# Up projection of a two-layer decoder step: the first pair of weight tiles as eight plain block products

## What was changed

The first pair of tiles in each layer is made by eight plain block products, four result blocks of two products each, accumulated in PSUM. Its operands are the blocks themselves: B11 (held in x11) and B21 (x21) are split tile by tile, each quarter as soon as it is shifted, and TensorE waits for each quarter; x12 and x22 are split whole (x12 in T3's place until that is formed). The weight sums of the first pair fall away. The activation sums T1, T2, T4 and T3, which the second pair needs, are formed and split after the four blocks. ScalarE reads the four results of the first pair from PSUM with the ReLU; VectorE reads none of them. The first pair's hidden sums stand behind T4's split in VectorE's order, and the third pair's A21, A12 and A22 are loaded behind them. The core of the diff (in the list of ScalarE's new order the removed lines are left out):

```diff
-            return 7 * g + pos - 11
+            return 4 if (g, pos) == (1, 5) else 7 * g + pos - 11
...
-            for w in (A11, A21, A22, A12):
+            for w in (A11, A21, A12, A22):
...
+            FIRST_POS = [A_POS[w] for w in (A11, A21, A12, A22)]
+            SCALED = ((0, 0, x11), (0, KH, x21), (1, 0, x12), (1, KH, x22))
+            XS_T1, XS_T2, XS_T3, XS_T4 = 11, 12, 13, 14
...
+                    def spill_first():
+                        sp.wait_ge(*past(h_done, 4))
+                        spill(0, D_P3, sp7[:, I_B22, :])
+                        spill(0, D_P1, sp7[:, I_B11, :])
+                        spill(0, D_P2, sp7[:, I_B21, :])
+                        sp.wait_ge(*past(x_t, 4))
+                        load_ring(2, A11)
+                        sp.wait_ge(*past(h_t, 1))
+                        spill(0, D_P7, sp7[:, I_T3, :])
+                        sp.wait_ge(*past(h_t, 2))
+                        spill(0, D_P5, sp7[:, I_T1, :])
+                        sp.wait_ge(*past(h_t, 3))
+                        spill(0, D_P6, sp7[:, I_T2, :])
+                        sp.wait_ge(*past(h_t, 4))
+                        spill(0, D_P4, sp7[:, I_T4, :])
...
+                    load_up(sp, layer, 1, A22)
                     for d in range(2, KT8):
                         sp.dma_start(xs[:, d, :], x[:, d, :]).then_inc(x_rest_st, 16)
                     for g in range(GROUPS):
                         load_ring(g + 1, A12)
-                        if g:
+                        if g == 0:
+                            spill_first()
+                            load_ring(2, A21)
+                            continue
...
+                    def tile_upper(i):
+                        act.wait_ge(*past(x_shifted, i + 1))
+                        act.activation(ohi[(O_B11, O_B21)[i // 4]][:, i % 4, :], SCALED[i // 4][2][:, i % 4, :],
+                                       ACT.Copy).then_inc(x_hi, 1)
+
+                    def x_upper(pos, src, shifted, sums):
+                        act.wait_ge(*past(x_smp, 1))
+                        act.wait_ge(*past(x_shifted, shifted))
+                        if sums:
+                            act.wait_ge(*past(x_t, sums))
+                        act.activation(ohi[pos][:], src[:], ACT.Copy).then_inc(x_hi, 1)
+
+                    def first_squared(a, bank, mm, done):
+
+                        act.wait_ge(*past(u_mm, mm))
+                        act.wait_ge(*past(x_smp, 1))
+                        act.wait_ge(*past(x_first_st, 32))
+                        act.activation(two(a), dbank(bank), ACT.Relu).then_inc(done, 1)
+                        act.wait_ge(*past(done, 1))
+                        act.activation(a, a, ACT.Square).then_inc(h_done, 1)
...
+                    for pos in FIRST_POS:
                         up_hi(0, pos)
                     for i in range(8):
                         shift(i)
+                        tile_upper(i)
                     for i in range(8, 12):
                         shift(i)
+                    x_upper(O_T3, x12, 12, 0)
+                    first_squared(sp7[:, I_B11, :], 0, 2, r11_done)
                     for i in range(12, 16):
                         shift(i)
+                    x_upper(O_B22, x22, 16, 0)
+                    act.wait_ge(*past(x_rest_st, 16 * (KT8 - 2)))
+                    first_squared(sp7[:, I_B21, :], 1, 3, r21_done)
+                    for pos in HI_TURN[0:3]:
+                        up_hi(1, pos)
+                    first_squared(b12[:], 2, 6, r12_done)
+                    for pos in HI_TURN[3:7]:
+                        up_hi(1, pos)
+                    x_upper(O_T1, o32[O_T1], 16, 1)
+                    first_squared(sp7[:, I_B22, :], 0, 7, r22_done)
+                    x_upper(O_T2, o32[O_T2], 16, 2)
+                    copy1(1)
+                    copy5(1)
+                    x_upper(O_T3, o32[O_T3], 16, 4)
+                    x_upper(O_T4, o32[O_T4], 16, 4)
+                    copy_u2(1)
...
+                                if ready is not None and q == 0:
+                                    pe.wait_ge(*past(x_hi, ready + k))
+                                    pe.wait_ge(*past(x_lo, ready + k))
...
+                    for w, pos, to, fresh in ((A11, O_B11, 0, True), (A21, O_B11, 1, True), (A12, O_B21, 0, False),
+                                              (A22, O_B21, 1, False), (A11, O_T3, 2, True), (A21, O_T3, 0, True),
+                                              (A12, O_B22, 2, False), (A22, O_B22, 0, False)):
+                        s = ring(0, A_POS[w])
+                        pe.wait_ge(*past(u_whi, hi_count(0, A_POS[w])))
+                        pe.wait_ge(*past(u_wlo, lo_count(0, A_POS[w])))
+                        if (w, pos) == (A21, O_T3):
+                            pe.wait_ge(*past(r11_done, 1))
+                        if pos in (O_T3, O_B22):
+                            pe.wait_ge(*past(x_hi, 9 + (pos == O_B22)))
+                            pe.wait_ge(*past(x_lo, 9 + (pos == O_B22)))
+                        ins = product(pair[to], rhi[s], rlo[s], ohi[pos], olo[pos], slice(0, P), fresh,
+                                      {O_B11: 1, O_B21: 5, O_T3: None, O_B22: None}[pos])
+                        if (w, pos) != (A11, O_B11):
+                            ins.then_inc(u_mm, 1)
...
+                    def tile_lower(i):
+                        pos = (O_B11, O_B21)[i // 4]
+                        dve.wait_ge(*past(x_hi, i + 1))
+                        dve.tensor_tensor(olo[pos][:, i % 4, :], SCALED[i // 4][2][:, i % 4, :], ohi[pos][:, i % 4, :],
+                                          ALU.subtract).then_inc(x_lo, 1)
+
+                    def x_lower(pos, src, ready):
+                        dve.wait_ge(*past(x_hi, ready))
+                        dve.tensor_tensor(olo[pos][:], src[:], ohi[pos][:], ALU.subtract).then_inc(x_lo, 1)
 
                     def x_sum(dst, a, b):
...
-                    weight_sums(0)
-                    for i in range(8):
+                    for i in range(4):
                         scaled(i)
+                    for i in range(4):
+                        tile_lower(i)
+                        scaled(4 + i)
+                    for i in range(4):
+                        scaled(8 + i)
+                        tile_lower(4 + i)
                     samples()
-                    dve.wait_ge(*past(x_shifted, 8))
-                    dve.wait_ge(*past(x_smp, 1))
-                    x_sum(o32[O_T1], x12, o32[O_B11])
-                    x_lower(O_B11)
-                    for i in range(8, 12):
-                        scaled(i)
-                    dve.wait_ge(*past(x_shifted, 12))
-                    dve.wait_ge(*past(x_t, 1))
-                    x_sum(o32[O_T2], o32[O_B22], o32[O_T1])
-                    x_lower(O_T1)
+                    x_lower(O_T3, x12, 9)
                     for i in range(12, 16):
                         scaled(i)
+                    x_lower(O_B22, x22, 10)
+                    weight_sums(1)
                     dve.wait_ge(*past(x_shifted, 16))
+                    dve.wait_ge(*past(x_smp, 1))
+                    x_sum(o32[O_T1], x12, x11)
+                    dve.wait_ge(*past(x_t, 1))
+                    x_sum(o32[O_T2], x22, o32[O_T1])
+                    x_lower(O_T1, o32[O_T1], XS_T1)
                     dve.wait_ge(*past(x_t, 2))
-                    x_sum(o32[O_T4], o32[O_B21], o32[O_T2])
-                    x_lower(O_T2)
-                    x_sum(o32[O_T3], o32[O_B22], x12)
-                    x_lower(O_B22)
-                    x_lower(O_T3)
-                    x_lower(O_B21)
-                    read12(0)
-                    x_lower(O_T4)
-                    read22(0)
-                    weight_sums(1)
-                    read11(0)
+                    x_sum(o32[O_T4], x21, o32[O_T2])
+                    x_lower(O_T2, o32[O_T2], XS_T2)
+                    dve.wait_ge(*past(u_mm, 5))
+                    x_sum(o32[O_T3], x22, x12)
+                    x_lower(O_T3, o32[O_T3], XS_T3)
+                    x_lower(O_T4, o32[O_T4], XS_T4)
+                    dve.wait_ge(*past(x_rest_st, 16 * (KT8 - 2)))
+                    dve.wait_ge(*past(h_done, 4))
                     hidden_sums(0)
-                    for g in range(1, GROUPS):
+                    hidden_last(0)
+                    read12(1)
+                    read22(1)
+                    weight_sums(2)
+                    read11(1)
+                    hidden_sums(1)
+                    for g in range(2, GROUPS):
                         hidden_last(g - 1)
                         read12(g)
                         weight_sums(g + 1)
```

More of the change, by code:

```diff
@@ L259, in hybrid_step @@
         x12 = at("x12", [P, KH, H2], F32, ops + OPB * 13)
-        put = region(ops + OPB * 12)
+        x11 = at("x11", [P, KH, H2], F32, ops + OPB * 4)
+        x21 = at("x21", [P, KH, H2], F32, ops + OPB * 12)
```

(98 more changed lines are left out.)

## The computation

```python
def modulate(h, shift, scale):
    return h * (1 + scale[:, None, :]) + shift[:, None, :]
...
def sq_relu_mlp(h, w_up, w_down):
    return jnp.square(jax.nn.relu(h @ w_up)) @ w_down
...
        for i in range(DEPTH):
...
            x = x + g1[:, None, :] * m
            h = modulate(rmsnorm(x, norm_ffn_g[i]), sh2, sc2)
            x = x + g2[:, None, :] * sq_relu_mlp(h, w_up[i], w_down[i])
```

## Where the time went without the edit

| | |
|---|---|
| median of 3 runs | 2287.04 us (2286.95 to 2293.18) |
| the profiled execution: its time, its span | 2287.49 us, 2285.8 us |
| TensorE busy, share of the span | 2093.7 us, 92% |
| VectorE, ScalarE, GpSimd busy | 60%, 46%, 46% |
| mean granted TensorE clock | 0.95 |
| split weight matmuls of the up projection (`pair<-ohi,rhi`): idle before them | 41.2 us, 40.0 of it for `olo` of L2511 |
| weight sums of one pair on VectorE (L2471 to L2480) | 4 of 0.68 to 0.69 us |
| load of one block of up weights, 256 KB, median from issue to landing | 3.3 us |

### Its profile

The page is one execution under the profiler, slowest core; times in us unless marked ns, Lnnn a source line. Parts: engine busy times, 40 slices in busy tenths (PEclk is TensorE's granted clock), DMA queues, the critical chain, the costliest instruction groups (busy, mean ns, idle before and its releaser), DMA issues. The chain is left out here.

```text
span 2285.8 us, 38835 instructions
## 1 busy us (share of the span) xinstructions
PE 2093.7 (92%) x15370; PEld 1919.2 (84%) x15370; DVE 1370.8 (60%) x2155; ACT 1049.6 (46%) x1577; POOL 1046.3 (46%) x693
## 2 busy tenths in 40 slices
PE   5998999779989599999999999685999999999987
PEld 4886489445569599999999999685999999999986
DVE  1524789877541765555565558648655555655596
ACT  4313667746542555455533332265555455333324
POOL 4110011337746254455475557322554455655563
PEclk8998999879999799999999999797999999999997
DMA  8454474500032344444544343203434446443332
GB/s 297 160 159 128 128 229 159 185 20 1 1 113 84 122 146 141 151 156 143 207 169 151 130 153 114 85 4 118 166 134 139 151 151 217 154 157 141 133 138 91
DMA packets 236081, 309.98 MB, mean 136 GB/s; under 512 B 19789, under 2 KB 174653, under 8 KB 228213
## 3 DMA queue, kind: packets, MB, share of 16 engines
q1 hardware_dynamic: 229245, 293.07, 37.8%
q10 hardware_dynamic: 4160, 8.65, 1.0%
q0 software_dynamic: 2496, 5.77, 0.9%
HBM read 225.06 MB, written 80.84 MB: 134 GB/s over the span
## 5 line engine op out<-in xcount | busy, mean ns | idle before, releaser
L2394 PE MATMUL pair<-ohi,rhi 128*128 128x264 f32 x1792 | 516.1, 288 | 41.2 <-DVE olo L2511 40.0
L2394 PE MATMUL pair<-ohi,dhi 128*128 128x264 f32 x1792 | 513.4, 286 | 25.6 <-issue 23.4
L2394 PE MATMUL pair<-ohi,rlo 128*128 128x264 f32 x1792 | 514.2, 287 | 0.0
L2394 PE MATMUL pair<-olo,rhi 128*128 128x264 f32 x1792 | 513.5, 287 | 0.0
L2394 PE MATMUL pair<-ohi,dlo 128*128 128x264 f32 x1792 | 511.6, 286 | 0.0
L2394 PE MATMUL pair<-olo,dhi 128*128 128x264 f32 x1792 | 510.9, 285 | 0.0
L2368 POOL TENSOR_TENSOR rlo<-r,rhi 128x512 fp32r<-128x512 f32 x224 | 337.5, 1540 | 357.0 <-DVE r L2480 342.1
L2394 PEld LDWEIGHTS pair<-ohi,rhi 128*128 128x128 f32 x1792 | 342.1, 191 | 42.7 <-issue 42.6
L2394 PEld LDWEIGHTS pair<-ohi,dhi 128*128 128x128 f32 x1792 | 339.5, 189 | 27.7 <-issue 27.7
L2376 POOL TENSOR_TENSOR dlo<-raw_a,dhi 128x512 fp32r<-128x512 f32 x160 | 283.5, 1803 | 157.5 <-ACT dhi L2289 157.2
L2394 PEld LDWEIGHTS pair<-ohi,rlo 128*128 128x128 f32 x1792 | 342.6, 191 | 0.0
(11 more groups left out here) (342 smaller groups left out, 3629.8 us busy)
## 6 DMA issues: line engine op xcount, KB each, us to landing
hid_spill<-sp SPq DMA_DIRECT2D x224, 264.0 KB, 2.3
o<-hid_spill SPq DMA_DIRECT2D x56, 1056.0 KB, 5.0
r<-in_w_up_dram SPq DMA_DIRECT2D x128, 256.0 KB, 3.3
raw_a<-in_w_down_dram SPq DMA_DIRECT2D x32, 1024.0 KB, 5.3
mraw_i<-in_w_mod_dram SPq DMA_DIRECT2D x20, 1024.0 KB, 5.7
mraw_q<-in_w_mod_dram SPq DMA_DIRECT2D x12, 1024.0 KB, 5.0
x_spill<-x SPq DMA_DIRECT2D x16, 528.0 KB, 6.4
x<-x_spill SPq DMA_DIRECT2D x4, 2112.0 KB, 7.5
```

Source lines behind the costliest of these rows:

```text
L2394: last = pe.matmul(out[:, q, 0:HQ], w[:, k, c], b[:, k, q * HQ:(q + 1) * HQ], start=(fresh and k == 0 and w is w_hi and b is b_hi), stop=( ...
```

## A guess before measuring

Tensor products were taken to bound the kernel, but VectorE's feeding of operands the start of each layer's up projection. A gain of 1.2 us a layer, about 2.4 in all, took 2287.0 to near 2285 us, range 2274 to 2296.

## On the chip

Change in run time: +0.33%.

The change made the kernel slower: 2296.07 us (median of 19 runs, 2291.12 to 2302.59) against 2287.71 us (19 runs, 2283.39 to 2293.18), a ratio of 1.0033 with a 95% interval of 1.0024 to 1.0043. That is 8.4 us more; 2.4 us less had been forecast.

A forecast was written before the change was run, and what follows sets the result against it.

The forecast's parts named there:

- The step of the forecast that failed: Third pair's blocks, loaded only behind the first pair's hidden sums near 824.5 us, were given 3.3 us of landing.
- the first products start about 769 us: Start of each layer's up projection: split tile by tile, first products start about 769 us instead of 779.8.
- the eighth product lies inside waits: First pair of tiles: the eighth product adds 2.9 us, inside TensorE's wait; the eight end at about 801 us.
- most of the head start is given back to VectorE's chain of sums: First pair ends 12 us earlier, mostly given back: VectorE owes all sums, 2.36 us each, and another split, 2.35 us.
- the third pair then runs at full pace: Third pair's start at 832.6 against 833.8 us was counted as 1.2 us gained a layer, with no clock term.
- The sum again, first layer: Third pair's start: hidden sums near 824.5, landing 3.3, weight sums 2.8, GpSimd splitting 1.5 us; put near 832.6.
- the forecast of 1.2 us earlier: Third pair starts near 832.6 us against 833.8 before: 1.2 us a layer, about 2.4 in all.
- The way that was named by which it could turn slower: GpSimd's splits on operand sums and queued spills delay loads 5 us; 4 us lost a layer, 2295 us; slower 0.24.

## Looking back

### Why the prediction was wrong

The forecast was 2285 us, a gain of 2.4 us; the kernel took 2296.07 us, 8.4 us more than before. The main cause, shown: the third pair's weight blocks are loaded only behind the first pair's hidden sums and spills, and TensorE stands still for them, 4.4 us in the first layer and 6.2 us in the second, and then restarts at half clock. With those three loads alone moved ahead, the first of them issued at 804.5 us instead of 825.9, the kernel took 2281.80 us, 0.31% less than the kernel before (2289.13 us beside it), and the wait fell to 1.1 us. The step of the forecast that failed is the time it gave those loads, 3.3 us behind the hidden sums; it measured 5.7 and 6.3 us.

- **That the first products start about 769 us and TensorE's waits for activations shrink: right.** The first split came at 769.3 us, the first matmul at 770.1 instead of 779.8, and the waits for split activations, 20.1 us in the first layer before, became 9.9 + 4.3 us.
- **That the eighth product lies inside waits: right.** With 22 of its 24 matmuls left out, the third pair's weight sums started 70.98 us behind the diagonals, against 70.92 us with it.
- **That most of the head start is given back to VectorE's chain of sums: right in mechanism; that the size fits is partly luck.** The hidden sums were put near 824.5 us and ended at 825.5. But five of the sums and splits ahead of them, priced at 2.35 to 2.36 us each, took 3.2 to 3.4 beside GpSimd's weight splits, 5.0 us more in all, and the scaling began at 766.57 instead of 765.71 us, because GpSimd now splits weights while VectorE makes the diagonals, which took 2.43 us instead of 1.36 (with GpSimd held back they took 1.36 again). Shorter work made up for it, above all the four hidden sums: they took 825.48 - 822.62 = 2.9 us with GpSimd done, where they had lasted 6.6 beside its splits in the kernel before.
- **That the loads land 3.3 us behind the hidden sums: the step that failed.** The path was named, its length was not. 3.3 us is the page's median from the issue of one load to its landing; the third pair's sums need three, and SyncE issues them one after another, the third 826.98 - 825.48 = 1.5 us behind the hidden sums. It landed 4.1 us after its issue, not 3.3, in a stretch in which the DMA engines, 92% busy, moved 280 GB/s: four spills of 264 KB and four loads of 256 KB, 2.1 MB, had been issued within 4.7 us (823.34 to 825.88 + 2.16 = 828.04). So the sums that wait for the loads started at 831.19 us, 5.7 us behind the hidden sums: 2.4 us more than forecast, 1.5 of it the wait for the third load's issue and about 0.9 its longer landing. In the second layer it was 1631.82 - 1625.57 = 6.3 us, 1.5 to the third load's issue and 4.7 to its landing. With the loads moved ahead the third was issued by itself, at 810.13 us, and landed in 2.8 us.
- **That the third pair then runs at full pace: missing from the sum.** A later start was priced as a shift. But TensorE had no work for 4.4 us, and its granted clock was 0.50 in the first 2.5 us behind the gap (1.2 instead of 2.4 GHz). From the third pair's first matmul to ScalarE's first copy it took 840.12 - 835.65 = 4.5 us; with the loads early, at a granted clock of 1.00 behind a gap of 1.1 us, it took 833.74 - 830.54 = 3.2. That is 1.3 us. In the second layer it took 5.1 us behind a gap of 6.2, 1.9 us more than the 3.2 us there with the loads early.
- **The sum again, first layer:** the third pair was to start at 832.6 us and started at 835.65. (The terms, 824.5 + 3.3 + 2.8 + 1.5, add up to 832.1, which had been put half a microsecond higher; 1.0 more from the hidden sums, 2.4 from the loads and 0.2 from the weight sums and the split behind them make 835.7.) From there to the copy the forecast counted 2.9 us, the distance between two copies, and 4.5 passed: 1.3 more for the clock and 0.3 because a product at full clock takes 3.2. So the forecast of 1.2 us earlier became 4.6 - 1.2 = 3.4 us later, which is the 840.12 against 836.70 us of the two traces. The second layer lost 4.8 us by the same path.
- **The way that was named by which it could turn slower** (splits on GpSimd and queued spills delaying the loads by 5 us, 4 us a layer, 2295 us) held both parts, and it came within 1.1 us of what was measured, in part by luck: in the first layer the loads let the weight sums start 3.4 us later than forecast (831.19 against 824.5 + 3.3 = 827.8), not 5, and the clock, which it left out, made up most of the rest. The loads queued behind the spills are shown. GpSimd's part, the 5.0 us above on five operations of VectorE between 799 and 816 us, is seen in the trace and not separated; what the kernel would gain without that overlap wasn't tried.

The Trainium skill, in the page "DMA: Bandwidth & Descriptors", section "Rules for kernel authors", says to issue a DMA early, compute, and wait for its semaphore late. The runs agree: the same three loads, issued from 804.5 us on instead of from 825.9 in the first layer and about as much earlier in the second, are worth 13.2 us by the traces.

### What to carry to other kernels

When a change moves work ahead, follow also the loads whose place in the queue is tied to that work: here the third pair's weights came late though their slots had been free for more than 10 us. Price a group of loads to the landing of the last: count the issues that stand ahead of it in its queue, about 0.5 us each here, and a landing in a busy stretch (4.1 and 4.7 us here), not the median landing of one. And if a forecast holds a new gap of several microseconds on TensorE, price the first product behind it at half clock as the bad case: here that was 1.3 and 1.9 us.

### What the runs showed of the hardware

A weight split on GpSimd and an operation of VectorE with two inputs from SBUF slow each other. VectorE's operations of 128x2112 went from 2.35 to between 3.2 and 3.4 us, the diagonals from 1.36 to 2.43 us, each by 0.8 to 1.1 us; one that had begun before GpSimd's first split, at 796.68 us, kept its 2.35. GpSimd's seven splits took 21.30 us there, 3.0 us each, and 10.61 us, 1.5 each, for the third pair. The Trainium skill, in "SBUF — State Buffer", section "Who interferes with whom", says that a VectorE instruction with two SBUF inputs contends with a GpSimd instruction that reads SBUF; the trace agrees, with these numbers.

TensorE's granted clock was 1.00 behind the gaps of 1.1 us and 0.50 behind those of 4.4 to 6.2 us ahead of the third pair. In between, the length of the gap alone did not decide. In the kernel after the change a product behind a gap of 3.42 us ran at full clock (first row), and with the loads moved ahead one behind a gap of 2.08 us ran at half (second row):

```profile
812.71 0.36 PE L2442 MATMUL pair<-ohi,rhi 128*128 128x264 f32 x1 [3.42 <-DVE olo L2581]
...
812.19 0.56 PE L2445 MATMUL pair<-ohi,rhi 128*128 128x264 f32 x1 [2.08 <-DVE olo L2584]
```
